# Expert weights of a mixture-of-experts stage stored partition by partition in device memory

### What does this kernel compute?

```python
D_MODEL, N_EXPERTS, D_EXPERT, TOP_K, ROW_BLOCK = 1024, 32, 512, 2, 128

def run(args):                       # one block of 128 rows, one expert
    xb, e = args
    return (jax.nn.silu(xb @ wg[e]) * (xb @ wu[e])) @ wd[e]

ys = lax.map(run, (xs, blk_exp)).reshape(R, t.shape[1])
ys = ys * row_gate[:, None].astype(ys.dtype)
return jax.ops.segment_sum(ys, row_tok, num_segments=N + 1)[:N]
```

### What does the change do?

The host stores each expert's tensors in the order partition, chunk, column. One partition's share of a tensor is then one contiguous run of 16 KiB, where it was eight rows of 2 KiB (gate, up) or four rows of 4 KiB (down). The loads take that array as it is; their sizes, order, waits and places in the on-chip memory stay, and the numbers in every partition are the same.

```diff
@@ attend_mix, SyncE
-            sp.dma_start(pre["wg"][:, 0, :, :], dr["w_e_gate"].rearrange("l e (c p) f -> (l e) p c f", p=P)[0]).then_inc(pre["g_in"], 16)
+            sp.dma_start(pre["wg"][:, 0, :, :], dr["w_e_gate"][0]).then_inc(pre["g_in"], 16)
...
-            sp.dma_start(pre["wu"][:, 0, :, :], dr["w_e_up"].rearrange("l e (c p) f -> (l e) p c f", p=P)[0]).then_inc(pre["u_in"], 16)
+            sp.dma_start(pre["wu"][:, 0, :, :], dr["w_e_up"][0]).then_inc(pre["u_in"], 16)
@@ experts, SyncE
-            wgv = dr["w_e_gate"].rearrange("l e (c p) f -> (l e) p c f", p=P)
-            wuv = dr["w_e_up"].rearrange("l e (c p) f -> (l e) p c f", p=P)
-            wdv = dr["w_e_down"].rearrange("l e (c p) d -> (l e) p c d", p=P)
+            wgv = dr["w_e_gate"]
+            wuv = dr["w_e_up"]
+            wdv = dr["w_e_down"]
@@ kernel, host
+        if name in ("w_e_gate", "w_e_up", "w_e_down"):
+            rows, n = a.shape[-2:]
+            a = _np.ascontiguousarray(a.reshape(N_EXP, rows // P, P, n).transpose(0, 2, 1, 3))
```

### What did one profiled run look like?

How to read it: one execution, slowest core, us unless ns; L and a number is a source line. 1 busy time by engine, 2 the same in 40 slices (tenths; PEclk the granted TensorE clock), 3 DMA queues, 4 the chain that set the end, 5 groups by cost and what they waited for, 6 DMA issues and landing times. The chain is left out here.

```text
span 2802.3 us, 38824 instructions
## 1 busy us (share of the span) xinstructions
PE 2671.6 (95%) x11801; PEld 1600.5 (57%) x11802; DVE 1528.7 (55%) x2880; ACT 763.7 (27%) x2102; POOL 715.8 (26%) x1000
## 2 busy tenths in 40 slices
PE   8999999999999987899999999879999999999996
PEld 6767777767777767455555555534444444444442
DVE  3455555555555555577677767644444444544443
ACT  1212222222222221555556566201111111111111
POOL 2111111111111120121222221243443434434332
PEclk9999999999999998899999999889999999999998
DMA  7000000100000018322212111579998878898883
GB/s 256 31 31 34 26 26 26 39 32 34 26 26 26 30 58 299 113 96 91 79 58 76 61 46 47 168 278 386 389 388 300 323 250 325 326 338 325 295 287 131
DMA packets 234249, 432.73 MB, mean 154 GB/s; under 512 B 32226, under 2 KB 89954, under 8 KB 234160
## 3 DMA queue, kind: packets, MB, share of 16 engines
q1 hardware_dynamic: 168688, 324.48, 32.4%
q0 software_dynamic: 30768, 94.78, 9.2%
q10 hardware_dynamic: 34704, 12.37, 1.8%
HBM read 324.78 MB, written 94.95 MB: 150 GB/s over the span
## 5 line engine op out<-in xcount | busy, mean ns | idle before, releaser
L686 PE MATMUL z_psum<-w_in_sb,hT 128*128 128x512 f32 x1088 | 484.6, 596 | 0.0
L680 PE MATMUL z_psum<-hT,w_in_sb 128*128 128x128 f32 x3264 | 375.4, 276 | 3.1 <-DMA w_in_sb<-in_w_in 3.1
L680 PEld LDWEIGHTS z_psum<-hT,w_in_sb 128*128 128x128 f32 x3264 | 370.4, 193 | 4.0 <-issue 4.0
L2126 PE MATMUL gate_psum<-w_in_sb,block_rows_T 128*128 x720 | 321.9, 601 | 15.4 <-DVE block_rows_T L2032 9.5
L686 PEld LDWEIGHTS z_psum<-w_in_sb,hT 128*128 128x128 f32 x1088 | 200.4, 190 | 222.0 <-issue 220.9
L2140 PE MATMUL down_psum<-w_down_sb,hidden_T 128*128 x720 | 316.3, 592 | 1.1 <-DVE hidden_T L2048 1.1
L2130 PE MATMUL up_psum<-w_in_sb,block_rows_T 128*128 x720 | 316.3, 592 | 0.0
L314 POOL TENSOR_TENSOR level_decay<-log_decay 128x256 f32<-128x256 f32 x116 | 77.1, 665 | 691.6 <-DVE level_operand L509 691.6
L1993 ACT ACTIVATE square_out<-block_out 128x1024 f32<-128x1024 f32 x45 | 46.2, 1027 | 756.2 <-issue 741.0
L1317 ACT ACTIVATE w_in_sb<-score_psum,neg_max 128x512 f32<-128x512 f32 (+3 forms) x320 | 196.9, 622 | 201.9 <-DVE neg_max L1404 201.6
L2126 PEld LDWEIGHTS gate_psum<-w_in_sb,block_rows_T 128*128 128x128 f32 x720 | 138.6, 193 | 191.5 <-issue 191.5
(11 more groups left out here) (319 smaller groups left out, 3318.0 us busy)
## 6 DMA issues: line engine op xcount, KB each, us to landing
w_in_sb<-in_w_e_gate SPq DMA_DIRECT2D x32, 2048.0 KB, 13.3
w_in_sb<-in_w_e_up SPq DMA_DIRECT2D x32, 2048.0 KB
w_down_sb<-in_w_e_down SPq DMA_DIRECT2D x32, 2048.0 KB
w_in_sb<-in_w_in SPq DMA_DIRECT2D x7, 2048.0 KB, 20.6
hidden_by_lane<-hidden ACTq DMA_DIRECT2D x720, 16.0 KB
scratch_z<-z_ring SPq DMA_DIRECT2D x34, 256.0 KB, 2.0
scratch_y<-w_in_sb SPq DMA_DIRECT2D x17, 512.0 KB, 2.6
scratch_h<-h SPq DMA_DIRECT2D x17, 512.0 KB, 2.6
```

The costliest lines, as they stand in the source:

```text
L680: mm = pe.matmul(out[:, hd * P:(hd + 1) * P], w[:, g, c, hd * P:(hd + 1) * P], hT[:, u, c, :], start=(c == 0), stop=(c == DC - 1))
L686: mm = pe.matmul(out[:, :], hT[:, u, c, :], w[:, g, c, :], start=(c == 0), stop=(c == DC - 1))
L2126: mm = pe.matmul(gps[:, :], xT[:, u, c, :], part(wg, slot, c), start=(c == 0), stop=(c == DC - 1))
```

### How fast was the old version?

| what | value |
|---|---|
| timed executions | 2799.8, 2800.6, 2802.83 us; median 2800.6 us |
| span of the profiled execution | 2802.3 us |
| TensorE matmul busy | 2671.6 us (95%) |
| mean granted TensorE clock | 0.981 of full speed |
| loads of expert weights | 3 x 32 issues of 2048 KB |
| DMA packets | 234249, 432.73 MB; 32226 under 512 B, 89954 under 2 KB, 234160 under 8 KB |
| chain that ended last | PE 32%, DMA 2%; gate, up and down matmuls 11% each |

### What did the forecast say?

TensorE was taken to bound the expert stage, with gains only at its start: 1.8 us of the wait and some of the slow matmuls, about 3 us, so 2800.6 - 3 = 2797.6 us. Predicted 2797.5 us, between 2788 and 2811.

### What happened to the run time?

Change in run time: +2.5%.

The kernel became slower: 2872.6 us (median of 4 runs, 2862.26 to 2875.12) against 2800.97 us (4 runs, 2799.8 to 2802.83). The ratio is 1.0246, with a 95% interval of 1.0234 to 1.0258.

A forecast was written before the change was run, and what follows sets the result against it.

The forecast's parts named there:

- each run of 16 KiB becomes one packet: Weight loads: each 16 KiB run was assumed to become one packet in place of eight or four.
- the full DMA engines lose a little less between packets: Start of expert stage: estimated some 5% of the 36 us from first load to 1875.38, 1.8 us of the wait.
- the wait of 4.86 us for gate weights at the start: Start of expert stage: TensorE's wait for gate weights issued at 1849.95, expected to shrink by 1.8 us.
- slow matmuls behind it: First gate product: took 10.12 us against 6.8 us at the busy mean, another 3.3 us, some of it expected back.
- The bound of 4.9 + 3.3 = 8.2 us: Start of expert stage: the most to be had, from the gate-weight wait plus the slower gate product.
- behind the start TensorE never waits: Expert stage behind its start: TensorE busy for all of 150 and of 200 us, so no change expected there.
- The rival: Second block's gathered rows: 32 pieces per engine wait behind long packets, land some 20 us later; slower by over 0.2%: 0.22.
- named in one sentence: Hidden rows and running sums: could be held up likewise, later only while weights are in flight; no size given.

### Why was the prediction wrong?

The main cause first. Each weight load became 128 packets of 16 KiB in place of packets of 2 and 4 KiB. The DMA engines serve the weight queue and ScalarE's queue of small transfers in turns: 591 packets of each in the same 24 us. So each of the 48 small packets per engine that spread a block's hidden rows now takes a turn of about 0.65 us, the spread took 37.8 us in the first block where a block has about 21 us, VectorE waited 112.9 us for it in all, and behind VectorE the matmuls of the next gate product: TensorE's waits grew by 58.7 us. The time follows the packet: 2872.6 us with packets of 16 KiB, 2827.4 us with 8 KiB, 2805.0 us with 4 KiB, and 2802.6 us with the weights in the new place but packets as before. Leaving out half of the small transfers, with packets of 16 KiB, gave 2815.1 us.

Point by point:

- That each run of 16 KiB becomes one packet: right, 12288 of them by count.
- That the full DMA engines lose a little less between packets, some 5%: right in kind and too small. From 1868 to 1892 us they moved 412 GB/s in place of 377, 9% more.
- That the wait of 4.86 us for gate weights at the start shrinks, with slow matmuls behind it worth 3.3 us more, and the kernel ends near 2797.5 us: the wait for those weights did vanish, and the gain never arrived. The product that had waited for them waited for the hidden rows instead, 24.5 us. The bound of 4.9 + 3.3 = 8.2 us was also too high from the start. That product waits for VectorE's write too, which in the kernel before began at 1873.65 us; 0.90 us later is 1874.55, and the product started at 1875.38. So 0.83 us of the 4.86 could be had.
- That behind the start TensorE never waits, with the DMA engines full or not, so that a change of the weight loads changes nothing there: this is the step that failed. That no wait shows says that each transfer lands within its slack, not that the slack is large. The spread must land before VectorE writes the next block's hidden rows, 18 to 21 us later. In the kernel before, by the packet counts of its queue, the last packet of the first spread went 1.9 us before that write and that of the second 3.4 us. When the spread slowed, 14.8 us of slower matmuls came on top of 58.7 us of new waits, from the first blocks to the last ones.
- The rival, that the gathered rows of the second block wait behind long packets, 32 turns of 0.68 us, and the kernel ends near 2820 us: the mechanism is the one that acted, and the price of a turn was right (0.65 us measured). The victim was wrong. The transpose of those rows began at 1849.49 us where it had begun at 1849.35. That the gathers got in ahead of most of the weights is likely, as the first was issued 1.2 us before the first weight load (1837.33 and 1838.50), but no run tried it. The hidden rows, with 48 packets for each engine and block in place of 32, were named in one sentence and given no time.
- So the mechanism that decided had a chance of 0.22 and a cost of 20 us, charged once at the start; it measured 72 us, as it came back along the whole stage: VectorE waited for the spread 20 times. The small packets of a block (34704 / 45 blocks / 16 engines = 48) could be had from the page of the kernel before, and 48 turns of the 0.68 us that the prediction had worked out are 33 us, more than the 21 us of a block: the multiplication that would have put the hidden rows first was one line away.

### What carries over to other kernels?

Before a load is made of longer runs, list the small transfers that share the DMA engines with it, and multiply: packets of the small ones per engine and round, times the time of one long packet. Here that was 31 us against a round of 21 us, and the small ones became the bottleneck although the long load itself got faster and nothing had waited before. Runs of a middle length can be tried cheaply by a change of the host's layout and of the views that load it; here 4 KiB cost almost nothing, though it brought nothing either. A transfer that is off the critical path should be judged by its slack, not by the absence of waits; the packets that its queue has moved by the moment at which they are needed show that slack, here 1.9 us. And where an engine waits for two things, a gain on the one ends at the other: of 4.86 us put down to the weights 0.83 us were theirs.

### What did the runs show of the hardware?

- Two DMA queues with work moved equal numbers of packets though most packets of the one were of 16 KiB (527 of 591) and those of the other of 512 B and less: 591 and 591 in 24 us, and from 1868 to 1880 us three queues moved 272, 273 and 272.
- With longer weight packets the full engines moved more: 377 GB/s with 2 and 4 KiB, 386 with 4 KiB, 402 with 8 KiB and 412 GB/s with 16 KiB, all from 1868 to 1892 us.
- A transfer of 512 KB on the queue of the small ones, the row of final weights, took 33.1 us to land behind them and beside the long packets, and 7.0 us before.
